# Weight tiles fetched by two transfers of 4096-byte rows instead of one of 8192-byte rows

## The chip, the cores and the metric

The kernel runs on the 8 cores of one Trainium2 chip, as eight copies of one program on different data. The metric is the device time in microseconds (us) of the slowest core. A core has a TensorE (PE) for matmuls, a VectorE (DVE), a ScalarE (ACT), a GpSimd (POOL), a SyncE (SP) that here only issues transfers, and 16 DMA engines that carry the transfers between memory (HBM) and the core's SBUF of 128 partitions.

## What is computed

One layer of a decoder trunk on x (256 positions, 1024 channels) with a conditioning vector c: RMS norm, shift and scale from c, a sparse attention mixer (compressed, selected and window branches), a gated residual, then the same around a SwiGLU channel mixer. All of it is float32. Cut to what matters for this change, namely which weights have to be read:

```python
mod    = silu(c) @ ada_w + ada_b                  # ada_w 1024 x 6144, six vectors of 1024
h      = rms_norm(x, norm_mix_w) * (1 + scale) + shift
proj   = h @ w_in                                 # q, k, v of three branches, gates
blocks = compress(k_c, v_c, cmp_w1, cmp_w2)       # cmp_w1 2 x 2048 x 128
o      = gates[0] * o_c + gates[1] * o_s + gates[2] * o_w
x      = x + gate_mix * (o @ w_out)
h2     = rms_norm(x, norm_ffn_w) * (1 + scale2) + shift2
x      = x + gate_ffn * ((silu(h2 @ w_gate) * (h2 @ w_up)) @ w_down)   # 1024 x 2816, 2816 x 1024
```

## The kernel before

Each core works on 64 of the 256 positions (four groups of cores) and one half of the output channels (two halves). To do so it reads nearly all weights itself, as a single stream that the host has laid out: the DRAM tensor `stream` has 128 rows, one for each partition, and each row holds that partition's part of every tile, one tile behind the other in the order in which the core needs them. `stream_plan` (L69 to L90) writes this order out by hand as 70 tiles (name, number, width in floats): the modulation weights mixed with the projections `ck` and `v` first, then `q`, `cw1`, `gates`, more modulation, `w_out`, three rounds of `gate` and `up`, and `down` last. 59 tiles are 2048 floats wide (8192 bytes in each of 128 rows, 1 MiB in all, which the profile writes as 1024 KB), 8 are 1536 wide (6144-byte rows, the `gate` and `up` tiles of round 2), 2 are 512 wide (`down_end`), and one (`gates`) is 384 wide. `PITCH` (L95) sets the length of a row of `stream`: 134720 floats.

In SBUF the tiles land in `ring` (L136), 14 slots of 2048 floats in each partition; tile n goes to slot n % 14. SP issues one transfer for each tile, in the order of the plan (L290 to L301). From the fifteenth tile on it first waits until the tile that was in the slot has been consumed: the semaphores `v_used`, `mod_used` and `used` (L295 to L299) are raised by the last matmul, or on DVE by the last reduction, that reads a tile. Each slot has its own semaphore `slot_in`, which the transfer raises by 16 once it has landed. Two readers wait for it: `modulate` on DVE (L523 to L534), which multiplies a modulation tile by `c_all` and sums it (L530), and `arrived` on PE (L726 to L729), which is called ahead of the matmuls of a tile (the projections at L759, and `col_tiles` at L735 for q, w_out, gate, up and down).

Ahead of the stream SP issues three transfers, two for `x_nat` (L287, rows of 4096 bytes) and one for `small` (L289). At the end it waits for `out_ready` and writes `result` (L303). No other engine issues a transfer in this program. Behind the last tile there are its matmuls (L735), two DVE instructions (L719, L720) and the write of the result.

Of the kernel before, what the change touches and what calls it, by code (L numbers as in the profile page):

```python
# [51 lines left out]
NSLOT = 14  # L52
# [59 lines left out]
def trunk_kernel(nc, dram):  # L112
    with ExitStack() as ctx:  # L113
        def sem(name):
            return ctx.enter_context(nc.semaphore(name))
# [17 lines left out]
        def sb(name, shape):  # L133
            return at(name, shape, region(sized(shape)))

        ring = sb("ring", [P, NSLOT, SLOT])  # L136
# [87 lines left out]
        slot_in = [sem(f"slot_in{i}") for i in range(NSLOT)]  # L224
# [33 lines left out]
        def weights_of(name, n):  # L258

            return ring[:, TILE_AT[name, n] % NSLOT, 0:PLAN[TILE_AT[name, n]][2]]  # L260

        def done(name):

            return max(at_n for (n, _), at_n in USED_AT.items() if n == name) + 1
# [19 lines left out]
        @block.sync  # L284
        def _(sp):
            for t in range(TT):
                sp.dma_start(x_nat[:, t, :], dram["x_nat"][t * P:(t + 1) * P, :]).then_inc(x_in[t], 16)  # L287
                if t == 0:
                    sp.dma_start(small[:], dram["small"]).then_inc(small_in, 16)  # L289
            for n, (name, j, width) in enumerate(PLAN):  # L290
                if n >= NSLOT:

                    before = PLAN[n - NSLOT][0:2]
                    if before[0] == "v":
                        sp.wait_ge(v_used, before[1] + 1)  # L295
                    elif before[0] in MODS:
                        sp.wait_ge(mod_used, MOD_AT[before] + 1)
                    else:
                        sp.wait_ge(used, USED_AT[before] + 1)  # L299
                at = STREAM_AT[n]  # L300
                sp.dma_start(ring[:, n % NSLOT, 0:width], dram["stream"][:, at:at + width]).then_inc(slot_in[n % NSLOT], 16)  # L301
            sp.wait_ge(out_ready, 1)
            sp.dma_start(dram["result"], out_sb[:]).then_inc(out_done, 16)  # L303
            sp.wait_ge(out_done, 16)
# [187 lines left out]
        def _(ve):  # L492
# [30 lines left out]
            def modulate(name, n, out, bias_at):  # L523

                at_n = TILE_AT[name, n]
                ve.wait_ge(slot_in[at_n % NSLOT], 16 * (at_n // NSLOT + 1))
                w = weights_of(name, n)
                for a in range(2):
                    part = w[:, a * D:(a + 1) * D]
                    ins = v.tensor_tensor_reduce(part, part, c_all[:], 1.0, small[:, bias_at + a:bias_at + a + 1],  # L530
                                                 ALU.mult, ALU.add, out[:, a:a + 1])
                ins.then_inc(mod_used, 1)

                ve.wait_ge(mod_used, MOD_AT[name, n] + 1)  # L534

            def second_modulation(j):
                modulate("ffn_mod", j, ffn_mod[:, j, :], SMALL["b_ffn"].start + 2 * j)
                if j == KD - 1:
                    v.scalar_tensor_tensor(out=scale[:, 1, :], in0=ffn_mod[:, :, 0], scalar=1.0, in1=sm("w_ffn"),
                                           op0=ALU.add, op1=ALU.mult).then_inc(cols_ready, 1)  # L540
# [4 lines left out]
            for j in range(KD):  # L545
                modulate("mix", j, mix_mod[:, j, :], SMALL["b_mix"].start + 2 * j)
                link(v.scalar_tensor_tensor(out=scale[:, 0, j:j + 1], in0=mix_mod[:, j, 0:1], scalar=1.0, in1=sm("w_mix")[:, j:j + 1],
                                            op0=ALU.add, op1=ALU.mult))
                ve.wait_ge(xn_turned, j + 1)
                v.tensor_scalar(hT[:, j, 0:SEQ], bank[TURN_BANK[j % 2]][:, 0:SEQ], scale[:, 0, j:j + 1], mix_mod[:, j, 1:2],  # L550
                                ALU.mult, ALU.add).then_inc(h_ready, 1)
                if j == 4:
                    ve.wait_ge(own_copied, 1)
                    v.tensor_scalar(xn_own[:], x_own[:], root_own[:], None, ALU.mult).then_inc(own_ready, 1)
# [125 lines left out]
            for n in range(4):  # L680
                modulate("gm", n, gm_col[:, 2 * n:2 * n + 2], SMALL["b_gm"].start + 2 * n)
# [41 lines left out]
        def _(pe):  # L723
            t = nc.tensor

            def arrived(name, n):  # L726
                at_n = TILE_AT[name, n]
                pe.wait_ge(slot_in[at_n % NSLOT], 16 * (at_n // NSLOT + 1))
                return weights_of(name, n)  # L729

            def col_tiles(out, lhs, rhs, first, last):
# [44 lines left out]
            for k in range(KD):  # L776
                pe.wait_ge(h_ready, k + 1)
                if k + 2 < KD:
                    turn_x(k + 2)
                if k == KD - 1:  # L780

                    pe.wait_ge(own_ready, 1)
                    for q in range(NBLK):
                        last = t.transpose(bank[TURN_BANK[0]][:, q * P:(q + 1) * P], xn_own[:, q * P:(q + 1) * P], ident[:])
                    last.then_inc(own_turned, 1)
                w = arrived("ck", k // 2)
                c0 = (k % 2) * D
                project(k, w[:, c0:c0 + 512], C)
                last = project(k, w[:, c0 + 512:c0 + D], K)
                if k % 2:  # L790
                    last.then_inc(used, 1)
                w = arrived("v", k // 4)
                if k == 0:

                    pe.wait_ge(own_copied, 1)
                c0 = (k % 4) * 512
                last = project(k, w[:, c0:c0 + 512], V)
                if k % 4 == 3:
                    last.then_inc(v_used, 1)
# [14 lines left out]
            for n in range(4):  # L814
                w = arrived("q", n)
                for kk in range(2):
                    k = 2 * n + kk
                    last = col_tiles(bank[Q_BANK], hT[:, k, SEQ:SEQ + TQ], w[:, kk * D:(kk + 1) * D], k == 0, k == KD - 1)
                last.then_inc(used, 1)
                if n == 1:  # L820

                    pe.wait_ge(c_copied, TT)
                    for block_n in range(3):
                        turn_c(block_n)
                if n == 2:
                    turn_c(3)
# [275 lines left out]
```

## Time and profile before

| | |
|---|---|
| median of 3 runs | 222.12 us (222.06 to 223.24) |
| the profiled execution: its own time | 224.46 us |
| its span on the slowest core (core 0), first to last instruction | 222.7 us |
| spans of the other cores | 220.4 to 222.1 us |
| PE busy (share of the span) | 178.5 us (80%) |
| DVE busy | 102.4 us (46%) |
| ACT, POOL busy | 38.8 us (17%), 29.1 us (13%) |
| moved by DMA | 70.33 MB, mean 316 GB/s |

The profiled execution is a fourth one. Its own time has 1.8 us around the span (224.46 to 222.7), and it lies 2.3 us above the median. "Busy" for PE counts matmuls whose ends are modelled, so it is not the same as PE working at its peak. The spans of the eight cores lie within 1% of each other, and each core has its own trace. A packet is what one DMA engine moves as one piece; the profile counts packets, with their sizes in classes, and gives the time that the packets of a queue took as a share of 16 engines' time.

### The profile page before, as it was taken

The page shows a single profiled execution, that of the slowest core. Times are in us where ns is not written, and L with a number is a line of the kernel's source. Part 1 is how long each engine was busy: PE and PEld are TensorE (multiplying, and loading weights), DVE is VectorE, ACT ScalarE, POOL GpSimd, SP SyncE. Part 2 cuts the span into 40 slices and gives each one's busy share as a digit, 9 for nine tenths or more (in the row PEclk, how much of TensorE's full clock was granted, in tenths as well). Part 3 has the DMA queues.
Part 4 walks back from the last instruction along what each step waited for, and adds up shares of the span by engine and source line. Part 5 has one row for each costly group of instructions (what it writes and reads, how often), then busy time and mean ns, then how long its engine had stood idle before and what let it go on. Part 6 is the DMA issues. An engine that isn't in the chain of part 4 may idle for free.

```text
span 222.7 us, 2055 instructions; the slowest of 8 cores (220.4 to 222.7 us)
## 1 busy us (share of the span) xinstructions
PE 178.5 (80%) x745; PEld 79.6 (36%) x745; DVE 102.4 (46%) x228; ACT 38.8 (17%) x98; POOL 29.1 (13%) x52
## 2 busy tenths in 40 slices
PE   0398699999999958969776799399999877857644
PEld 0234244434443418835333433133333112213322
DVE  0392857193259596645999994314610101000001
ACT  2411000000007010416488701121001100100000
POOL 7291000008910502000000000000000000000000
PEclk9999988888888886855768888768888888999999
DMA  5999999999999999999999999999999999999950
GB/s 133 278 327 337 327 331 331 338 325 331 328 349 334 321 347 324 318 340 344 322 333 340 324 337 335 330 337 334 347 334 338 330 322 331 335 342 344 334 192 27
DMA packets 10667, 70.33 MB, mean 316 GB/s; under 512 B 1184, under 2 KB 1568, under 8 KB 3104
## 3 DMA queue, kind: packets, MB, share of 16 engines
q1 hardware_dynamic: 10656, 70.19, 94.8%
q8 instruction: 6, 0.10, 0.2%
q14 instruction: 5, 0.04, 0.1%
HBM read 70.05 MB, written 0.13 MB: 315 GB/s over the span
## 4 chain that ended last, share of the span: by engine, by line
PE 35%; DMA 34%; issue 21%; DVE 6%; SPq 1%; ACT 0%; POOLq 0%; POOL 0%; DVEq 0%
DMA ring<-stream 34%; PE bank L759 19%; PE bank L735 9%; DVE blocks L583 3%; PE bank L833 3%; DVE ring L530 1%; PE bank L855 1%; SPq L301 1%; PE bank L753 1%; DVE k_nat L589 1%; PE bank L843 1%; PE bank L957 0%; SPq L287 0%; PE bank L809 0%; POOLq L113 0%
## 5 line engine op out<-in xcount | busy, mean ns | idle before, releaser
L530 DVE CUSTOM_DVE_ANT_0 ring<-ring,c_all,small 128x1024 f32<-128x1024 f32 x44 | 55.2, 1291 | 24.8 <-DMA ring<-stream 24.3
L735 PE MATMUL bank<-ring,h2T 128*64 128x512 f32 (+1 forms) x192 | 48.1, 649 | 8.2 <-DMA ring<-stream 7.6
L759 PE MATMUL bank<-ring,hT 128*128 128x512 f32 x96 | 49.4, 674 | 0.0
L735 PEld LDWEIGHTS bank<-ring,h2T 128*64 128x64 f32 x192 | 14.9, 153 | 38.9 <-issue 22.7
L759 PEld LDWEIGHTS bank<-ring,hT 128*128 128x128 f32 x96 | 20.0, 215 | 23.5 <-issue 23.5
L345 POOL TENSOR_TENSOR root<-var,minus_half 128x2 f32<-128x2 f32 (+4 forms) x5 | 6.4, 1277 | 79.2 <-DVE var L691 45.9
L735 PE MATMUL bank<-ring,actT 128*64 128x256 f32 x88 | 10.6, 385 | 5.3 <-DMA ring<-stream 5.3
L877 PE MATMUL bank<-kT,qz 128*128 128x512 f32 x16 | 13.4, 961 | 0.4 <-DVE negmax L643 0.4
L365 POOL TENSOR_SCALAR bias<-dist,small 128x256 f32<-128x256 f32 x8 | 8.3, 1036 | 33.0 <-PE bank L753 33.0
L713 DVE SCALAR_TENSOR_TENSOR act_f<-sg,bank 128x512 f32<-128x512 f32 (+1 forms) x3 | 1.9, 643 | 23.1 <-PE bank L735 23.1
L742 PE MATMUL bank<-c_diag,ones 128*128 128x512 f32 x4 | 3.7, 1090 | 9.0 <-DVE c_diag L511 9.0
L393 ACT ACTIVATE kcv<-bank 128x1024 f32<-128x1024 f32 x2 | 1.9, 1021 | 50.6 <-PE bank L759 50.6
L708 DVE SCALAR_TENSOR_TENSOR sg<-th,bank 128x512 f32<-128x512 f32 (+1 forms) x3 | 1.9, 641 | 17.3 <-ACT th L483 17.3
L424 ACT ACTIVATE prob<-prob,negmax 128x256 f32<-128x256 f32 x16 | 8.0, 499 | 10.8 <-DVE negmax L643 10.8
L483 ACT ACTIVATE th<-bank 128x512 f32<-128x512 f32 (+1 forms) x3 | 1.7, 562 | 44.8 <-PE bank L735 44.8
L735 PEld LDWEIGHTS bank<-ring,actT 128*64 128x64 f32 x88 | 5.9, 136 | 9.8 <-DMA ring<-stream 7.4
L583 DVE TENSOR_TENSOR blocks<-bank,small 64x512 f32<-64x512 f32 (+1 forms) x8 | 7.9, 982 | 2.8 <-PE bank L809 2.6
L735 PE MATMUL bank<-ring,hT 128*64 128x512 f32 x32 | 9.1, 708 | 0.0
L735 PE MATMUL bank<-ring,oT 128*64 128x512 f32 x32 | 8.8, 702 | 0.0
L833 PE MATMUL bank<-ring,blocks 128*64 128x128 f32 x64 | 5.7, 365 | 3.0 <-DVE blocks L583 3.0
L719 DVE TENSOR_TENSOR mixed<-bank,gf_b 128x256 f32<-128x256 f32 x1 | 0.4, 425 | 16.6 <-PE bank L735 16.6
L888 PE MATMUL bank<-ident,prob 128*128 128x128 f32 x32 | 6.2, 329 | 2.3 <-ACT pt L437 2.2
(164 smaller groups left out, 158.4 us busy)
## 6 DMA issues: line engine op xcount, KB each, us to landing
ring<-stream SPq DMA_DIRECT2D x59, 1024.0 KB, 26.0
ring<-stream SPq DMA_DIRECT2D x8, 768.0 KB, 29.1
x_nat<-x_nat SPq DMA_DIRECT2D x2, 512.0 KB, 5.8
ring<-stream SPq DMA_DIRECT2D x2, 256.0 KB, 28.8
ring<-stream SPq DMA_DIRECT2D x1, 192.0 KB, 25.1
result<-out_sb SPq DMA_DIRECT2D x1, 128.0 KB, 1.7
small<-small SPq DMA_DIRECT2D x1, 121.0 KB, 5.7
```

Of the source, the lines that this page charges most:

```text
L301: sp.dma_start(ring[:, n % NSLOT, 0:width], dram["stream"][:, at:at + width]).then_inc(slot_in[n % NSLOT], 16)
L345: g.tensor_tensor(root[0:parts, w], var[0:parts, w], minus_half[0:parts, 0:w.stop - w.start], ALU.pow).then_inc(root_ready, 1)
L365: g.tensor_scalar(bias[:, m, :], dist[:], slope, None, ALU.mult)
L424: s.activation(prob[:, m % 4, br, :], prob[:, m % 4, br, :], ACT.Exp, bias=negmax[:, m, br:br + 1], scale=-1.0, accum_out=den[:, m, br:br ...
L530: ins = v.tensor_tensor_reduce(part, part, c_all[:], 1.0, small[:, bias_at + a:bias_at + a + 1], ALU.mult, ALU.add, out[:, a:a + 1])
L583: last = v.tensor_tensor(dst, src, spread(spread(pos, 1, count), 1, G), ALU.add)
L735: ins = t.matmul(out[TQ * ct:TQ * ct + TQ, 0:n], lhs, rhs[:, ct * n:(ct + 1) * n], start=first, stop=last)
L742: t.matmul(bank[half][:, :], ones[:], c_diag[:, 4 * half:4 * half + 4, :].rearrange("p k n -> p (k n)"), start=True, stop=True).then_inc(c ...
L759: last = t.matmul(bank[banks[tt]][:, :], hT[:, k, tt * P:(tt + 1) * P], w, start=(k == 0), stop=(k == KD - 1))
L833: ins = t.matmul(bank[5][TQ * kv:TQ * kv + TQ, 0:P], blocks[:, kv, l, :], w1[kv][:, l * P:(l + 1) * P], start=(l == 0), stop=(l == STRIDE ...
L877: t.matmul(bank[S_BANK[m % 2]][:, :], qz[:, hp, i, :], kT[:, i // 2].rearrange("p b n -> p (b n)"), start=True, stop=True).then_inc(s_read ...
L888: last = t.transpose(bank[PT_BANK[m % 2]][:, to:to + P], prob[:, m % 4, br, kt * P:(kt + 1) * P], ident[:])
```

## The change

Every tile of the stream is fetched by two transfers, one for the left half of its columns and one for the right half, both issued by SP one behind the other once the slot is free. Both raise the slot's semaphore by 16, so the two readers wait for multiples of 32 in place of 16. The layout in DRAM, the ring, the order of the tiles and all the arithmetic stay as they are.

```diff
@@ -298,7 +298,8 @@
                     else:
                         sp.wait_ge(used, USED_AT[before] + 1)
                 at = STREAM_AT[n]
-                sp.dma_start(ring[:, n % NSLOT, 0:width], dram["stream"][:, at:at + width]).then_inc(slot_in[n % NSLOT], 16)
+                for part in (slice(0, width // 2), slice(width // 2, width)):
+                    sp.dma_start(ring[:, n % NSLOT, part], dram["stream"][:, at + part.start:at + part.stop]).then_inc(slot_in[n % NSLOT], 16)
             sp.wait_ge(out_ready, 1)
@@ -523,7 +524,7 @@
                 at_n = TILE_AT[name, n]
-                ve.wait_ge(slot_in[at_n % NSLOT], 16 * (at_n // NSLOT + 1))
+                ve.wait_ge(slot_in[at_n % NSLOT], 32 * (at_n // NSLOT + 1))
                 w = weights_of(name, n)
@@ -725,7 +726,7 @@
                 at_n = TILE_AT[name, n]
-                pe.wait_ge(slot_in[at_n % NSLOT], 16 * (at_n // NSLOT + 1))
+                pe.wait_ge(slot_in[at_n % NSLOT], 32 * (at_n // NSLOT + 1))
                 return weights_of(name, n)
```

## Rows read from the trace of the kernel before

**Rows 1.** The page, its 40 slices: DMA share in tenths, and GB/s.

```profile
DMA  5999999999999999999999999999999999999950
GB/s 133 278 327 337 327 331 331 338 325 331 328 349 334 321 347 324 318 340 344 322 333 340 324 337 335 330 337 334 347 334 338 330 322 331 335 342 344 334 192 27
```

**Rows 2.** The page, its packets by size and its queues.

```profile
DMA packets 10667, 70.33 MB, mean 316 GB/s; under 512 B 1184, under 2 KB 1568, under 8 KB 3104
...
q1 hardware_dynamic: 10656, 70.19, 94.8%
```

**Rows 3.** The DMA view of 20 to 175 us, core 0.

```profile
DMA packets 7204, 51.60 MB, mean 333 GB/s; under 512 B 806, under 2 KB 934, under 8 KB 934
...
q1 hardware_dynamic: 7196, 51.50, 99.4%
```

**Rows 4.** The chain of waits, in order of time from 205 us: start, us, what.

```profile
185.59 31.14 DMA ring<-stream
216.73 0.04 issue
216.77 2.83 PE bank L735 x24
...
219.70 0.43 DVE mixed L719
220.14 0.02 issue
220.16 0.42 DVE out_sb L720
```

**Rows 5.** Source line L301, the issue of the stream by SP.

```profile
L301 SPq DMA_DIRECT2D ring<-stream x70: 327/524/8542, 2.1 to 190.3; - x70
...
DMA to landing us min/median/max: 10.0/27.2/39.5
```

**Rows 6.** What SP waited for: us in total, times, longest us.

```profile
SPq L301 <- PE bank L759: 38.5, 4, 14.9
SPq L301 <- PE bank L735: 36.6, 21, 8.0
...
SPq L301 <- DVE ffn_mod L530: 25.8, 5, 14.9
```

**Rows 7.** The DMA view of 180 to 196 us, core 0.

```profile
DMA packets 972, 5.32 MB, mean 332 GB/s; under 512 B 110, under 2 KB 110, under 8 KB 965
```

**Rows 8.** Windows of core 0: busy times, granted clock, DMA share, GB/s (last).

```profile
120.00:150.00 30.00, 23.94 (x118) 10.88 (x120) 18.40 (x40) 8.41 (x22) 0.55 (x1) 0.78 1.00 332
150.00:174.00 24.00, 24.00 (x100) 8.47 (x98) 7.27 (x12) 2.07 (x4) 0.00 (x0) 0.81 0.99 338
180.00:196.00 16.00, 12.00 (x58) 3.83 (x56) 1.24 (x2) 1.09 (x2) 0.00 (x0) 0.90 1.00 332
200.00:212.00 12.00, 8.02 (x61) 3.97 (x59) 0.55 (x1) 0.49 (x1) 0.00 (x0) 1.00 0.99 339
```

**Rows 9.** The same four windows of core 7, the last of the eight.

```profile
120.00:150.00 30.00, 25.52 (x128) 10.33 (x130) 12.59 (x26) 3.67 (x10) 0.55 (x1) 0.89 0.98 331
150.00:174.00 24.00, 14.51 (x66) 4.88 (x64) 7.26 (x12) 1.45 (x3) 0.00 (x0) 0.93 1.00 337
180.00:196.00 16.00, 10.96 (x60) 3.71 (x56) 1.24 (x2) 1.09 (x2) 0.00 (x0) 1.00 1.00 330
200.00:212.00 12.00, 7.90 (x59) 3.98 (x59) 0.56 (x1) 0.49 (x1) 0.00 (x0) 1.00 0.99 335
```

## Prediction

> **What bounds the kernel now.** I read the page's slices first. PE is busy for 80% of the span, which would suggest PE, but the DMA line is a 9 in every slice from the second to the third last, and the rate stays near 333 GB/s whatever PE, DVE or ACT do in that stage [rows 1]. The DMA view of the long middle (20 to 175 us) says it more sharply: the packets of SP's queue took 99.4% of the 16 engines' time [rows 3]. So the engines never ran out of queued work, and the end is set by 70 MB through one queue. The chain of waits gives DMA only 34%, because it turns to PE wherever a transfer was issued only once PE had freed its slot; that is no loss of time as long as the queue still holds other tiles, and it does: from issue to landing a tile takes 27.2 us (median) and never under 10.0 us, against some 3.1 us that one tile takes by itself at 333 GB/s [rows 3, 5]. The end of the chain shows what lies behind the stream: the last transfer lands at 216.73 us, then come 2.83 us of matmuls, two DVE instructions and the write of the result [rows 4]. Those 6 us don't change. What counts is therefore how long the 16 engines need for a tile.
>
> Is a row now one packet? The page has 10667 packets, of which 3104 are under 8 KB, so 7563 are of 8192 bytes or more [rows 2]. The plan has 59 x 128 = 7552 rows of that size: one packet each. The 1184 packets under 512 bytes are 74 transfers x 16, one small packet on each engine that tells of the landing. In the changed kernel, q1 should have 10656 + 70 x 128 + 70 x 16 = 20736 packets [rows 2].
>
> **The change part by part.**
>
> *SP issues 70 transfers more.* One issue takes 0.524 us in the median [rows 5], so 37 us more on SP. In three of its waits alone SP stands idle for 38.5, 36.6 and 25.8 us [rows 6], and a tile has at least 10.0 us of queue ahead of it [rows 5]. The second half is issued some 0.5 us behind the first, and half a tile takes 1.6 us to move, so issuing outruns moving three times even at the start. Cost nothing; without that cover it would be 0.5 us a tile, less than what the tile's data takes.
>
> *The queue's depth.* One issue lasted 8542 ns [rows 5]: SP was held up in it because the queue was full. If the queue holds a number of transfers and not of bytes, it will hold half as much data, some 13 us in place of 27. That moves SP's time from its slot waits (longest 14.9 us [rows 6]) into issues that are held up, but a tile goes out late only if its slot comes free later than the data ahead of it drains, and neither moment changes. Cost nothing; the cover is the 10.0 us again.
>
> *DVE and PE wait for 32.* The same number of waits, each passed when the later half has landed. The halves stand one behind the other in the same queue, so that is when the whole tile's bytes are through. Nothing is queued that was not before. Cost nothing.
>
> *Transfers.* 70 more landings on every engine. Between packets the engines idled for at most 0.6% of 155 us, 0.93 us, and 806 / 16 = 50 transfers ended there [rows 3]: at most 19 ns for each, so 0 to 1.3 us for 70. I take half, 0.6 us.
>
> *Packets.* Each of the 16 engines moves 8 packets of 8192 bytes for a tile, and will move 16 of 4096. No stage of the stream has rows of 4096 bytes, so I bound the price of a packet by the nearest stage, round 2 of gate and up, whose rows have 6144 bytes: 180 to 196 us, where nearly every packet is under 8 KB [rows 7]. The rate there, by core: 332 on core 0 and 330 on core 7, mean of the eight 330.4 GB/s. In three windows with rows of 8192 bytes the means of the eight are 332.6 (120 to 150 us), 338.3 (150 to 174) and 333.5 (200 to 212) [rows 8, 9]. Per 1 MiB the 6144-byte rows need 1048.6 KB / 330.4 = 3.174 us; the others need 3.153 us in their slowest window and 3.132 us at the mean of the three (334.8). A MiB in 6144-byte rows is 10.67 packets on each engine in place of 8, so a packet costs 21 / 2.67 = 7.9 ns, or 42 / 2.67 = 15.7 ns by the mean. Core 0 shows 332 in both the first and the third window: 0 ns. So the price lies between 0 and 15.7 ns. 15.7 ns leans on the one fast window, and the windows with equal rows differ among themselves by more than that stage falls short. I take 4 ns, half of 7.9, between the two rows that are nearest to each other. A gain can't be excluded by these rows and is a rival. The stream is 134528 floats x 4 x 128 = 68.9 MB = 65.7 MiB: 65.7 x 8 x 4 ns = 2.1 us, with ends of 0 and 65.7 x 8 x 15.7 ns = 8.3 us.
>
> The Trainium skill (DMA: Bandwidth & Descriptors, "Why small descriptors are slow") has a fixed cost of about 3 cycles for each packet beside one cycle for each 32 bytes. By it 8192 bytes go from 259 to 262 cycles, 1.2%, and over the 206 us that 68.9 MB take at 334.8 GB/s the sum would be 2.4 us instead of 2.1 us. The same page's "Rules for kernel authors" wants at least 1 MiB in a DMA, which speaks against the change; the rows show the transfers of one queue following each other with at most 19 ns between them, so by the trace a half-sized transfer loses little [rows 3].
>
> *Sum:* 0 + 0 + 0 + 0.6 + 2.1 = +2.7 us (1.2%). Against the profiled execution: span 222.7 to 225.4 us, its own time 224.46 to 227.2 us. That execution is 2.3 us above the median of the runs; on the median I put 222.12 + 2.7 = **224.8 us**. For telling a difference of this kernel from none, 0.5% or 1.1 us is about what a measurement can do: under 221.0 is faster, over 223.2 slower.
>
> **The rivals.**
>
> *The memory sets the pace (no change).* All eight cores show the same rate within a few GB/s in windows where their engines are at 99 to 100% [rows 8, 9], as they would if they all waited for a shared memory. Then some nanoseconds of overhead in an engine only shorten its wait for data. For it: core 0 at 332 with either row length [rows 8]. Against: the eight-core mean is lowest in the stage with the smaller rows. Time: 222.1 us, up to 223.2.
>
> *Shorter reads stall less (faster).* Place: the reads of the 16 engines from `stream`, whose rows lie at a fixed pitch; with 4096-byte pieces the engines change rows twice as often and would collide less on the memory's banks. It decides if two packets of 4096 bytes together take less time than one of 8192. For it: the rate wanders between 318 and 349 GB/s over the slices with equal rows [rows 1], so something besides the engines slows them, and the window at 338.3 shows that better is possible [rows 8, 9]. If the whole stream ran at 338.3 instead of 334.8, it would save 206 us x 3.5 / 338.3 = 2.1 us: 220.0 us. Against: the 6144-byte stage is the slowest, not the fastest. The Trainium skill (DMA: Bandwidth & Descriptors, "iDMA fabric") reports about 702 GB/s for two cores of one memory stack, each loading with 1 MiB transfers and 4 KiB rows. That would be 351 GB/s for each, and 196 us for the stream in place of 206: 212 us. No row here has such a rate over a window.
>
> *The full price of a packet (clearly slower).* 15.7 ns for each packet and 19 ns for each transfer: +8.3 + 1.3 = 9.6 us, 231.7 us. For it: the mean over the windows. Against: it needs the fast window as the norm.
>
> *The change doesn't do what it says*, if 8192-byte rows already travelled as shorter packets. The packet count excludes that [rows 2].
>
> **How the numbers follow.** The forecast, a price of 2 to 8 ns with its transfers (223.3 to 227.5 us by itself): 0.47. No change: 0.28. Shorter reads stall less: 0.17. The full price: 0.08. Slower by over 0.5% is the first and the last, 0.55; same 0.28; faster 0.17. The range reaches down to 219.8, the rival with the better rate, and leaves out the large gain; upward it takes in most of the price between 8 and 15.7 ns, to 229.5.
>
> **What would show it right or wrong.** Right: 20736 packets on q1; the DMA digits stay 9 and the middle's share at 99%; the rate there falls from 333 to about 329 GB/s; the last transfer lands 2 to 3 us later; from there to the end still 6 us; SP shows about 140 issues of L301, with more time in issues that are held up, and no moment with an empty queue. Wrong on the price: the rate stays at 333, or rises. Wrong on the bound: a share of the engines well under 99% in the middle, with the shortest landing near one tile's own time, which would say that the queue ran dry because SP or its depth held the transfers up.

## Result and the profile after

The changed kernel takes 228.73 us (median, 227.85 to 229.61) beside 222.59 us for the kernel before in the same series: ratio 1.028, 95% interval 1.024 to 1.033. In two later series, each with its own runs of the kernel before, the ratio was 1.023 (1.019 to 1.027) and 1.027 (1.024 to 1.030). So it is slower by 2.3 to 2.8%, 5.2 to 6.1 us. The forecast was 224.8 us, +2.7 us.

The page of the changed kernel, its slices, packets and queue, against [rows 1, 2]:

```profile
DMA  5999999999999999999999999999999999999930
GB/s 151 268 304 360 335 335 334 337 327 310 314 319 334 332 349 319 333 305 319 334 315 351 325 329 334 309 324 338 324 341 320 336 323 319 323 316 340 320 117 24
DMA packets 20747, 70.33 MB, mean 309 GB/s; under 512 B 2304, under 2 KB 3328, under 8 KB 20736
...
q1 hardware_dynamic: 20736, 70.19, 95.3%
```

The packets are the 20736 that the change had to give, and no stream packet of 8192 bytes is left. The engines are still busy in every slice of the middle. The DMA view of 20 to 175 us, core 0, against [rows 3]:

```profile
DMA packets 14186, 50.88 MB, mean 328 GB/s; under 512 B 1575, under 2 KB 1831, under 8 KB 14177
...
q1 hardware_dynamic: 14177, 50.77, 100.6%
```

Where before 51.60 MB went through in this stretch, it is 50.88 MB now, with the engines just as full (a share a little over 100% comes from packets that overlap by some ns). The mean of the eight cores over this window fell from 334.4 to 328.8 GB/s. The engines work all the time and get less done. The end of the chain of waits and SP's side, against [rows 4], [rows 5] and [rows 6]:

```profile
203.75 17.54 DMA ring<-stream
221.29 0.04 issue
221.33 3.41 PE bank L736 x24
...
224.83 0.43 DVE mixed L720
225.27 0.03 issue
225.29 0.42 DVE out_sb L721
```

```profile
L302 SPq DMA_DIRECT2D ring<-stream x140: 432/1181/4621, 2.1 to 209.4; - x140
...
DMA to landing us min/median/max: 8.5/17.7/21.0
```

```profile
SPq L302 <- PE bank L736: 18.0, 11, 3.4
SPq L304 <- DVE out_sb L721: 15.3, 1, 15.3
SPq L302 <- PE bank L760: 5.0, 4, 1.9
```

The last data lands at 221.29 us in place of 216.73, 4.6 us later. The last 24 matmuls took 3.41 us in place of 2.83, and that is the other 0.6 us of the span's +5.2 us. It goes with the clock: in this stretch (215 to 222 us) the mean granted clock was 0.81, between the two levels of 1.2 and 2.4 GHz, and it was 0.81 from 200 to 212 us too, where the kernel before had 1.00, the upper level [rows 8]. The same window of core 0 here, and of core 3 of `again`, a later execution of the same changed kernel:

```profile
200.00:212.00 12.00, 8.52 (x45) 3.17 (x43) 0.56 (x1) 0.49 (x1) 0.00 (x0) 0.81 1.01 329
```

```profile
200.00:212.00 12.00, 7.46 (x51) 3.40 (x51) 0.55 (x1) 0.49 (x1) 0.00 (x0) 1.00 1.01 333
```

On all eight cores of `again` the last 24 matmuls took 2.83 or 2.84 us, and in `gap8k` below, which has the packets of the kernel before, they took 3.40 us or more on seven of the eight. So these 0.6 us belong to the execution and not to the change; what decides which clock an execution gets at its end stays open. `again`, without them, is still 5.2 us slower than the kernel before beside it.

As expected, SP's time moved from waits for a slot into issues that are held up (median 1181 ns in place of 524), because less data fits into the queue: a half is 17.7 us in it where a tile was 27.2. (The prediction had some 13 us, if the queue held a fixed number of transfers. It doesn't hold by transfers alone: one transfer for each tile in pieces of 4096 bytes, `rows4k` below, had 22.7 us, and in pieces of 2048 bytes, `rows2k`, 17.4.) But the shortest way to landing is still 8.5 us, with a half needing 1.6 us by itself. The queue never ran dry.

### The profile page after: what moved, and what is told of

Same layout as the page of the kernel before. It is cut to its first block, busy times and chain, and to the rows that moved or that the text cites. A ratio compares the mean times of both kernels' runs of the same rounds, so it can differ in the third digit from the quotient of the medians.

```text
span 227.9 us, 2125 instructions; the slowest of 8 cores (224.1 to 227.9 us)
## 1 busy us (share of the span) xinstructions
PE 174.4 (77%) x745; PEld 76.3 (33%) x745; DVE 102.7 (45%) x228; ACT 38.9 (17%) x98; POOL 29.3 (13%) x52
## 2 busy tenths in 40 slices
DMA packets 20747, 70.33 MB, mean 309 GB/s; under 512 B 2304, under 2 KB 3328, under 8 KB 20736
## 3 DMA queue, kind: packets, MB, share of 16 engines
q1 hardware_dynamic: 20736, 70.19, 95.3%
## 4 chain that ended last, share of the span: by engine, by line
DMA 40%; issue 21%; SPq 20%; PE 15%; DVE 2%; ACT 0%; POOLq 0%; POOL 0%; DVEq 0%
DMA ring<-stream 40%; SPq L302 19%; PE bank L736 10%; PE bank L834 2%; DVE ring L531 1%; PE bank L856 1%; PE bank L958 0%; PE bank L844 0%; SPq L287 0%; POOLq L113 0%; POOL root L346 0%; DVE xn_own L694 0%; PE bank L850 0%; DVE mixed L720 0%; ACT kc_nat L420 0%
## 5 line engine op out<-in xcount | busy, mean ns | idle before, releaser
L736 PE MATMUL bank<-ring,h2T 128*64 128x512 f32 (+1 forms) x192 | 52.6, 694 | 9.4 <-DMA ring<-stream 8.7
L760 PE MATMUL bank<-ring,hT 128*128 128x512 f32 x96 | 44.1, 612 | 0.0
L760 PEld LDWEIGHTS bank<-ring,hT 128*128 128x128 f32 x96 | 18.3, 196 | 20.7 <-issue 20.7
L736 PE MATMUL bank<-ring,actT 128*64 128x256 f32 x88 | 12.7, 442 | 3.1 <-DMA ring<-stream 3.1
L878 PE MATMUL bank<-kT,qz 128*128 128x512 f32 x16 | 11.8, 859 | 1.1 <-DVE negmax L644 1.1
L736 PEld LDWEIGHTS bank<-ring,actT 128*64 128x64 f32 x88 | 6.6, 155 | 8.9 <-DMA ring<-stream 5.5
L736 PE MATMUL bank<-ring,hT 128*64 128x512 f32 x32 | 7.7, 605 | 1.7 <-DMA ring<-stream 1.7
L736 PE MATMUL bank<-ring,oT 128*64 128x512 f32 x32 | 7.8, 633 | 0.0
L644 DVE CUSTOM_DVE_ANT_0 prob<-bank,bias 128x256 f32<-128x256 f32 x16 | 6.2, 423 | 3.5 <-PE bank L878 3.4
```

Of the source, the lines that this page charges most:

```text
L644: v.tensor_tensor_reduce(prob[:, m % 4, br, :], bank[S_BANK[m % 2]][:, br * SEQ:(br + 1) * SEQ], bias[:, m, :], 1.0, HUGE, ALU.add, ALU.mi ...
L736: ins = t.matmul(out[TQ * ct:TQ * ct + TQ, 0:n], lhs, rhs[:, ct * n:(ct + 1) * n], start=first, stop=last)
L760: last = t.matmul(bank[banks[tt]][:, :], hT[:, k, tt * P:(tt + 1) * P], w, start=(k == 0), stop=(k == KD - 1))
L878: t.matmul(bank[S_BANK[m % 2]][:, :], qz[:, hp, i, :], kT[:, i // 2].rearrange("p b n -> p (b n)"), start=True, stop=True).then_inc(s_read ...
```

## Experiments

The change does three things at once: it doubles the packets, it doubles the transfers, and it reads the two halves of a row at different times. The theories: **packets** (each packet costs its DMA engine some ns, whatever it carries), **transfers** (the landing, the issue or the queue's depth costs), **memory** (the memory works less well, or its limit hides an engine's overhead).

**The change again, beside the kernels below.** No edit.

> The changed kernel once more, beside the other three on one chip. Both theories expect what was measured: a ratio of 1.024 to 1.033 to the kernel before, 20736 packets, about 328 GB/s in the middle.

Measured 226.9 us beside 221.66 us, ratio 1.023 (1.019 to 1.027). A third time:

> The changed kernel a third time, on this chip, for a closer interval: ratio 1.02 to 1.03.

228.03 beside 222.57 us, 1.027 (1.024 to 1.030).

**Packets without transfers: rows4k.** One transfer for each tile; the halves of a row lie 256 bytes apart in DRAM, so that no piece is longer than 4096 bytes.

```diff
-sp.dma_start(ring[:, n % NSLOT, 0:width], dram["stream"][:, at:at + width]).then_inc(...)
+PARTS, GAP = 2, 64
+piece = width // PARTS
+sp.dma_start(ring[:, n % NSLOT, 0:width].rearrange("p (a m) -> p a m", a=PARTS),
+             dram["stream"][:, at:at + PARTS * (piece + GAP)].rearrange("p (a m) -> p a m", a=PARTS)[:, :, 0:piece]).then_inc(...)
```

Cut here: the starts of the tiles (`STREAM_AT`) and the host's layout leave room for the gaps.

> One transfer for each tile as before, but its rows travel as two pieces of 4096 bytes (the halves lie 256 bytes apart in DRAM). Theory 'packets' (each packet costs its engine some ns whatever it carries): all or nearly all of the slowdown is here, ratio 1.022 to 1.030, 19616 packets. Theory 'transfers' (landing packets, issue, a queue that holds a number of transfers): ratio 1.000 to 1.005, and from issue to landing still 26 us. Theory 'memory' (the two halves of a row are read at different times, so the memory works less well): here both halves of a row follow each other at once, so ratio near 1.00 as well.

228.29 us, ratio 1.028 (1.022 to 1.033). The page shows the doubled packets with the old number of landings (1184 packets under 512 bytes):

```profile
DMA packets 19627, 70.33 MB, mean 309 GB/s; under 512 B 1184, under 2 KB 2208, under 8 KB 19616
```

Repeated beside again2:

> One transfer for each tile in pieces of 4096 bytes, again, beside the changed kernel: if the 70 more transfers cost nothing measurable, the two ratios agree within 0.5%.

229.06 us, ratio 1.031 (1.027 to 1.035). The ratios differ by 0.4% the other way round: the kernel with fewer transfers is not the faster one. The mean span over all cores and runs is 225.4 us for both in this series (224.2 with 140 transfers and 224.4 with 70 in the earlier one). The packets carry the whole slowdown. In rows4k the two pieces of a row follow each other at once, so reading the halves at different times isn't what costs either. The median time from issue to landing fell from 27.2 to 22.7 us without a single transfer more, where 26 us were expected.

**The layout alone: gap8k.** As rows4k with PARTS = 1: the gap and the new pitch, but rows in one piece.

> Control for rows4k: its layout in DRAM (256 bytes of gap behind each tile, another pitch of the rows), but each row of a tile in one piece of 8192 bytes. If the packets made rows4k slow: ratio 0.997 to 1.003. If the layout did: 1.02 to 1.03.

222.8 beside 222.6 us, ratio 1.002 (0.998 to 1.005). The gap behind each tile and the new pitch cost nothing measurable. The gap between the two pieces of a row is in rows4k alone, but the changed kernel has no gap and lost as much.

**Three times the dose: rows2k.** As rows4k with PARTS = 4, rows in pieces of 2048 bytes.

> One transfer for each tile, rows in four pieces of 2048 bytes: three packets more for each 8192 bytes in place of one. Theory 'packets': the price is per packet, so three times the change's: ratio 1.065 to 1.085, rate in the middle 310 to 315 GB/s. Theory 'a threshold between 8192 and 4096 bytes': about the change's ratio again, 1.02 to 1.04. Theory 'overhead hides under the memory's limit until it is used up': more than three times, over 1.09.

237.61 us, ratio 1.068 (1.062 to 1.074), 315 GB/s in the middle (mean of the eight cores). The page:

```profile
q1 hardware_dynamic: 37536, 70.19, 96.7%
```

That is (37536 - 10656) / 16 = 1680 packets more on each engine, and it takes 15.0 us more: 8.9 ns each. Its rate against that of gap8k in the same series (315.1 and 338.1 GB/s, means of the eight cores over 20 to 175 us) gives nearly the same: 1048.6 / 315.1 - 1048.6 / 338.1 = 226 ns for a MiB, over 24 more packets 9.4 ns each. The changed kernel has 560 data packets more on each engine and takes 5.2 to 6.1 us more: 9.3 to 10.9 ns. The points lie on a straight line through no change; there is no threshold between 8192 and 4096 bytes.

**The price by itself: probe.** Behind its end the kernel before loads 1 MiB (L317 to L320) or 512 KB (L321) from `stream` into a free slot, 30 loads in all, each waited for before the next. `cut(parts, piece)` takes `parts` pieces of `piece` floats for each partition, 256 bytes apart in DRAM.

```diff
+for again in range(6):
+    landed(sp.dma_start(*cut(1, 2048)))    # L317: rows of 8192 bytes
+    landed(sp.dma_start(*cut(2, 1024)))    # L318: 2 x 4096
+    landed(sp.dma_start(*cut(4, 512)))     # L319: 4 x 2048
+    landed(sp.dma_start(*cut(8, 256)))     # L320: 8 x 1024
+    landed(sp.dma_start(*cut(1, 1024)))    # L321: 512 KB in rows of 4096
```

> The kernel before with 30 loads behind its end, each waited for by itself: 1 MiB in rows of 8192, 2 x 4096, 4 x 2048, 8 x 1024 bytes, and 512 KB in rows of 4096, six times each. With nothing queued and little else on the memory, the shortest time to landing of each form gives the engine's own price of a packet: if it is 7 to 12 ns, 8 packets more on each engine make the 2 x 4096 form 0.06 to 0.10 us longer, the 4 x 2048 form 0.17 to 0.29 and the 8 x 1024 form 0.4 to 0.67. If the price is the busy memory's and not the engine's: all four within 0.03 us. The 512 KB form against half of 1 MiB gives the fixed part of a landing, which a full queue hides.

The five source lines on core 0 (duration of the issue min/median/max; then issue to landing):

```profile
L317 SPq DMA_DIRECT2D ring<-stream x6: 327/340/341, 218.7 to 338.3; - x6
DMA to landing us min/median/max: 4.7/4.8/4.8
L318 SPq DMA_DIRECT2D ring<-stream x6: 378/379/382, 223.6 to 343.0; - x6
DMA to landing us min/median/max: 4.8/4.9/5.1
L319 SPq DMA_DIRECT2D ring<-stream x6: 373/378/379, 228.3 to 347.9; - x6
DMA to landing us min/median/max: 5.0/5.0/5.3
L320 SPq DMA_DIRECT2D ring<-stream x6: 368/368/368, 233.3 to 353.0; - x6
DMA to landing us min/median/max: 5.3/5.4/5.7
L321 SPq DMA_DIRECT2D ring<-stream x6: 340/340/340, 238.9 to 358.3; - x6
DMA to landing us min/median/max: 3.5/3.7/3.9
```

Landing times come in tenths, so the widest step tells most: 8 x 1024 has 56 packets more on each engine than 1 x 8192 and takes 0.6 us more, 10.7 ns each. On the other cores the shortest times are 4.6 to 4.8 us for L317 and 5.2 to 5.3 us for L320, which gives 7 to 13 ns. So a packet costs much the same with little else on the memory as in the full stream: its price doesn't come from the load on the memory, and it is not hidden under the memory's limit. Whether the ns pass in the DMA engine itself or at one end of its path, in the read or in the write, no run here separates. The 512 KB form shows the rest: half the bytes take 1.2 us less (3.5 to 4.7), so 1 MiB moves in 2.4 us and some 2.3 us are fixed; with a full queue nobody waits for those. By this estimate a packet of 8192 bytes takes 2.4 us / 8 = 300 ns by itself, against 386 ns in the full stream [rows 3]. So something that is loaded in the stream does slow the data down, and the price of a packet comes on top of it all the same.

**Transfers without packets: halves and even_odd.** The rows stay at 8192 bytes and each tile is split by partitions.

```diff
-for part in (slice(0, width // 2), slice(width // 2, width)):
+for rows in (slice(0, P // 2), slice(P // 2, P)):              # halves
+for rows in (slice(0, P, 2), slice(1, P, 2)):                  # even_odd
```

> Two transfers for each tile, split by partitions (0 to 63 and 64 to 127), so the rows keep 8192 bytes: 140 transfers, 11776 packets. Theory 'packets': ratio 1.000 to 1.005. Theory 'transfers': ratio 1.022 to 1.030. If both kernels with one half of the change show about half of it, the price is shared.

317.17 us, ratio 1.43 (1.42 to 1.44). Neither theory had this. The DMA view of 20 to 175 us, core 7 (the other cores have 225 to 242 GB/s), shows full engines at 230 GB/s:

```profile
DMA packets 5572, 35.70 MB, mean 230 GB/s; under 512 B 1114, under 2 KB 1242, under 8 KB 1242
...
q1 hardware_dynamic: 5564, 35.61, 101.8%
```

That is 1.018 x 155 x 16 / (5564 - 1114) = 567 ns for each data packet, where before it was 0.994 x 155 x 16 / (7196 - 806) = 386 ns [rows 3]. As a test of transfers it was unfit: it brought in a second thing, the place.

> Two transfers for each tile with 8192-byte rows again (11776 packets), but split into even and odd partitions in place of lower and upper half. The kernel with the halves took 1.43 times as long with the same packets. Theory 'the place': a transfer into 64 neighbouring partitions makes all 16 engines write through the ports of half the SBUF; here each transfer spreads over all 128, so the loss is gone, and what is left is the price of 70 more transfers alone: ratio 1.000 to 1.005. Theory 'the form': any transfer of 64 partitions is slow (a packet of 8192 bytes takes some 550 ns and not 386): ratio about 1.4 again.

224.8 us, ratio 1.010 (1.006 to 1.013). Spread over all partitions the 43% are gone, which points to the place. What is left, 0.6 to 1.3%, is more than expected. It belongs to 70 more transfers, or to the form with every second partition; the pair again and rows4k shows no price for 70 more transfers of 128 partitions, so I take it for the form, which no run here isolates.

**The other direction: pairs and pairs_mid.** Two neighbouring full tiles in one transfer, once both slots are free.

```diff
+PAIRED = [n for n in range(0, len(PLAN) - 1, 2) if PLAN[n][2] == PLAN[n + 1][2] == SLOT and n >= FIRST_PAIR]  # 14
+sp.dma_start(ring[:, slot:slot + len(tiles)].rearrange("p s m -> p (s m)")[:, 0:width],
+             dram["stream"][:, at:at + width]).then_inc(slot_in[slot], 16)
```

Cut here: SP's two waits for the slots, and the readers' wait, which for both tiles of a pair is the semaphore of the first one's slot.

> Two neighbouring full tiles in one transfer, rows of 16384 bytes (21 pairs, from the fifteenth tile on). Theory 'packets', if one packet can carry 16384 bytes: 21 x 8 = 168 packets fewer on each engine, 1 to 2 us less, ratio 0.990 to 0.998; if the rows are cut to 8192 bytes again, ratio 1.00. Theory 'transfers': 21 transfers fewer, about 0.3 x the change's 6 us, ratio 0.992. A tile of a pair lands up to 3 us later, which costs nothing while tiles land well ahead, and up to 3 us where PE waits for them at the end.

222.07 beside 221.66 us, ratio 1.001 (0.997 to 1.004). The page counts 21 x 144 = 3024 packets fewer, so one packet carries 16384 bytes:

```profile
DMA packets 7643, 70.32 MB, mean 319 GB/s; under 512 B 848, under 2 KB 1232, under 8 KB 2768
```

The gain is given back at the end. The chain of waits of core 1:

```profile
210.73 0.04 issue
210.77 4.56 PE bank L749 x40
215.33 0.03 issue
```

The last pair lands as a whole, so 40 matmuls and not 24 lie behind the last data, 4.56 us in place of 2.83. With pairs only up to tile 59 (`FIRST_PAIR <= n < LAST_PAIR`, 14 and 60):

> Pairs of tiles in one transfer (rows of 16384 bytes), but only up to tile 59, so that the last tiles land one by one as before. If the pairs at the end cost what they save (in the profile with all pairs 5.4 us lie between the last data and the write of the result, against 3.7 us): ratio 0.990 to 0.996. If pairs save nothing on the stream: 1.000.

221.01 beside 222.6 us, ratio 0.993 (0.991 to 0.996): 1.6 us faster than the kernel before.

```profile
q1 hardware_dynamic: 7920, 70.19, 93.7%
```

These are 10656 - 7920 = 2736 packets fewer, 171 on each engine, 9 ns each (5 to 12 by the ends of the interval). This version beats both kernels, by little but clear of the noise.

## Why the prediction missed the size

*The bound* was right: engines full, slower per byte, the end moved by the last data. *SP, the queue's depth, and the waits for 32* cost nothing, as said; the depth shrank (27.2 to 17.7 us) and nothing starved. *The landings* were put at 0.6 us of 0 to 1.3. In the means of the spans 70 more transfers show no cost, so the term was too high by up to its 0.6 us. Its bound was weaker than it looked, too: the changed kernel's share of 100.6% shows that packets overlap, so a share of 99.4% doesn't limit the idle time to 0.6%.

*The price of a packet* is the step that failed: the term was 2.1 us, and the whole slowdown of 5.2 to 6.1 us is in it. The prediction read 7.9 ns out of the 6144-byte stage, then halved it to 4 ns, "between the two rows that are nearest to each other", the other being 0 ns on core 0. Measured are 8.9 to 10.9 ns in the stream and about 10.7 ns alone. With 7.9 ns the term is 4.2 us in place of 2.1. The profiled pair lies between the two prices, nearer to 7.9: 334.4 to 328.8 GB/s in the mean of the cores is 1048.6 / 328.8 - 1048.6 / 334.4 = 53 ns for a MiB, 6.7 ns for each of 8 packets. The zero came from two windows of one core, 332 and 332, while the slices with equal rows scatter from 318 to 349 [rows 1]; such a tie says nothing, and averaging it with a reading over eight cores cut the term in half. The count was a little low as well: 65.7 x 8 = 526 packets, where every row of the 70 tiles is cut in two, 70 x 128 / 16 = 560. The remainder to 5.2 to 6.1 us is probably in the kernel before: its profiled execution was 2.3 us above its median, with a mean span of 221.5 us over the eight cores against 218.9 to 219.7 in the later series, so that its windows understate the usual rate. The profile of gap8k, with the same packets, has 338.1 GB/s in the mean of the eight cores, and 1048.6 / 328.8 - 1048.6 / 338.1 = 88 ns are 11 ns for each packet. It was taken on another occasion, so I count this as likely and not as shown.

*The rivals.* "The memory sets the pace" had a chance of 0.28 and the support of equal rates on all cores. rows2k and probe show the same price in the stream and alone, so the memory hides none of it. "Shorter reads stall less" did not happen: by the DMA views two packets of 4096 bytes take 2 x 1.006 x 155 x 16 / (14177 - 1575) = 396 ns against 386 [rows 3]. The 351 GB/s for each core that this rival worked out were reached in no run: the changed kernel has 328.8, and the highest mean of the eight is 340 in pairs. "The full price" had the nearer number: its 15.7 ns was too high, and its +9.6 us overshot as the forecast undershot. The page cited ahead of the result (the Trainium skill, DMA: Bandwidth & Descriptors, "Why small descriptors are slow") led to an estimate of 2.4 us by its 3 cycles. By the runs here a packet costs more than that, about 9 to 11 ns, and the measurement decides. "Rules for kernel authors" on the same page wants 1 MiB and more in a transfer; with a full queue, 512 KB transfers (again) did as well as 1 MiB ones with the same packets (rows4k).

## What to carry to other kernels

Where a stream keeps all DMA engines full, count the packets on each engine, and do it even if a shared memory looks like the limit. Here they cost 9 to 11 ns each: 560 more were 5.2 to 6.1 us, 171 fewer were 1.6 us. Make rows longer in the middle of a stream and keep the last tiles small, as whatever lands last is followed by all the work that waits for it. And when a price is read from two windows, compare the difference with the scatter of windows that should be equal before a zero is given any weight.

## Not expected of the hardware

Two transfers into partitions 0 to 63 and 64 to 127 took 567 ns for a packet of 8192 bytes, against 386 ns with all 128 partitions, and 1.43 times the whole kernel's time; split into even and odd partitions it was 1.01. The Trainium skill (DMA: Bandwidth & Descriptors, "Rules for kernel authors") advises against disjoint partition halves because they serialize on the same engines; here the loss is far larger than a second transfer's cost, and it hangs on which partitions they are.

One packet carries 16384 bytes, and the engines move 340 GB/s with such rows (20 to 175 us, mean of the eight cores of pairs) against 338.1 with 8192 (gap8k; 334.4 in the profile of the kernel before, which was 2.3 us above its median). The three profiles are of three series, so the difference of rates is rough; the count of packets and the ratio of pairs_mid are the evidence.

The last stretch depends on when PE's last weights come. In rows4k, core 0, PE was in part idle while a last landing was late, the granted clock fell to a mean of 0.57 in the next 4 us (near the lower level of 1.2 GHz), and the same 24 matmuls took 4.37 us; on core 1 it stayed at 1.00 (2.4 GHz) and they took 2.83 us. Windows of core 0, then of core 1:

```profile
215.00:219.00 4.00, 1.95 (x16) 1.06 (x16) 0.00 (x0) 0.00 (x0) 0.00 (x0) 1.00 0.46 158
219.00:223.00 4.00, 3.29 (x16) 1.91 (x18) 0.00 (x0) 0.00 (x0) 0.00 (x0) 0.57 0.03 9
```

```profile
215.00:219.00 4.00, 2.74 (x24) 1.64 (x26) 0.00 (x0) 0.00 (x0) 0.00 (x0) 1.00 0.32 119
219.00:223.00 4.00, 2.02 (x20) 1.05 (x16) 0.85 (x2) 0.00 (x0) 0.00 (x0) 1.00 0.02 8
```

That is 1.5 us on one core, as much as the whole gain of pairs_mid, and probably part of the spread between the runs: core 4 of rows4k took 4.52 us in the same place.
